# A hybrid decoder layer with 32 experts: products per pair of experts, a shorter routing chain, index sums split in three, a reordered end

## The chip, the cores and the metric

The kernel runs on one core of one Trainium2 chip. The metric is device time in microseconds (us), the median of the runs shown. One profiled execution of the same program gives the trace; its span is the time from its first to its last instruction.

## The reference

One layer, 512 tokens of width 1024, float32. A token mixer (attention and a pooling branch) comes first; it is not touched by the change. Then the routed feed-forward:

```python
g_logits = (t @ w_router_g) + b_router_g              # 4 groups, top 1
e_logits = ((t @ w_router_e) + b_router_e)            # 8 experts in the group, top 2
expert_id = g_idx * EXPERTS_PER_GROUP + e_idx
combine = einsum('tk,tke->te', e_w, one_hot(expert_id, N_EXPERTS))
...
    a = jnp.einsum('td,edf->tef', t, w1[g])           # 1024 -> 256
    b = jnp.einsum('td,edf->tef', t, w3[g])
    hid = jax.nn.silu(a) * b * combine[:, g, :, None]
    out = out + jnp.einsum('tef,efd->td', hid, w2[g]) # 256 -> 1024
```

Each of the 512 tokens picks 2 of 32 experts. Each expert has three matrices of 1 MB (w1, w3, w2).

## The kernel before, in words

**Engines and queues.** TensorE, VectorE, ScalarE and GpSimd run lists of instructions written out by hand, with semaphores between them. Loads of weights are all in SP's queue, in order; gathers and scatters of rows are in GpSimd's (POOL's).

**Up to the routing.** Projections and attention, then `project()` per token tile, `h2_transposes(t)`, and `router(t)`, which gives 36 logits per token. Between them `keep_warm(n, b)` issues n products nobody reads. VectorE takes the best group and the best two experts as one-hots (`oh1`, `oh2`); `maskm` is their sum. TensorE adds up `maskm` over tokens, so that PSUM bank 7 holds every token's rank within each expert and the counts. VectorE copies counts (`cnt`) and ranks (`rk`), makes `rm` = (rank + 1) x mask, and `one_hot(g, ts)` compares `rm` with 1 to 64: a matrix (`place`) that puts each token into a slot, 64 slots per expert, two experts (a pair) per 128 partitions. `slot_sums(g)` multiplies it with token numbers on TensorE; `indices(g)` turns the sums into row numbers, `gidx` for the gather and `sidx` for the scatter. There are two index groups: pairs 0 and 1, and pairs 2 to 15.

**A pair's work.** POOL gathers 128 rows of 4 KB (a number beyond the table skips an empty slot). `gather_transposes(q)` puts them into bank 0 and 1, `modulate_gathered(q)` scales them (VectorE four of eight blocks, ScalarE four) into `xgT`. `gate_up(n)` multiplies one expert's 64 slots with w1 and w3, its eight blocks of depth alternating between two halves of a bank. ScalarE copies the bank (L1206), `fold_halves(n)` adds the halves by products with `fold` and so also transposes them, ScalarE takes the tanh, VectorE forms the hidden values (`hidden`, two operations), and `down(n)` multiplies both experts of a pair with w2 into banks 6 and 7. `drain_y(q)` scales the result; POOL scatters it to a table in HBM (`y_d`).

**Order.** TensorE's `step(n)`: fold of n - 1, `gate_up(n)`, on even n `down(n - 2)`, then transposes of a coming pair. A ring of six experts holds weights: SP's `load13(e, s)` waits for `ab_done` (an expert's gate_up) of the expert six before, `load2` for `y_done` of the pair three before, all in one queue. 17 of the 18 first loads are issued before the routing ends; the w2 of expert 5 waits for the second index sums, since a `place` tile lies in its slot.

**The end.** The last two pairs (`LAST`; `STORED` = 14) are not scattered. `drain_last` scales them, `y_high` (ScalarE) and `y_low` (VectorE) split them into two parts, and `spread(q, n)` multiplies a slot-to-token matrix (`spreadT`) with them into the eight output tiles n. SP loads the stored rows (4 transfers of 1 MB, `rows_of`) once all scatters have landed; `add_stored(t)` adds a token tile's two rows to the residual (two linked VectorE operations of 128x1024), and L1765 adds each of the eight spread tiles. Then SP writes it out in eight pieces. `overflow_counts()` and what belongs to it serve experts with more than 64 tokens.

## Time and profile before

| | |
|---|---|
| runs | 661.02, 660.89, 656.96 us; median 660.89 us |
| profiled execution | 655.55 us |
| its span | 653.8 us, 7874 instructions |
| mean granted TensorE clock | 0.978 |
| TensorE / VectorE / ScalarE / POOL busy | 92% / 46% / 26% / 15% |
| HBM traffic | 165.36 MB read, 15.74 MB written |

The profile names an instruction by its engine (PE is TensorE, PEld its weight loads, DVE VectorE, ACT ScalarE, SPq and POOLq issue transfers), its line in the kernel, and the tiles written and read. Times are us from the first instruction. A granted clock of 1.00 is 2.4 GHz, 0.50 is 1.2 GHz. A float32 product stands as two instructions. Instructions on one engine overlap a little, so that a next one starts before the end shown for the last.

### The profile page before, as it was taken

The page shows a single profiled execution, that of the slowest core. Times are in us where ns is not written, and L with a number is a line of the kernel's source. Part 1 is how long each engine was busy: PE and PEld are TensorE (multiplying, and loading weights), DVE is VectorE, ACT ScalarE, POOL GpSimd, SP SyncE. Part 2 cuts the span into 40 slices and gives each one's busy share as a digit, 9 for nine tenths or more (in the row PEclk, how much of TensorE's full clock was granted, in tenths as well). Part 3 has the DMA queues.
Part 4 walks back from the last instruction along what each step waited for, and adds up shares of the span by engine and source line. Part 5 has one row for each costly group of instructions (what it writes and reads, how often), then busy time and mean ns, then how long its engine had stood idle before and what let it go on. Part 6 is the DMA issues. An engine that isn't in the chain of part 4 may idle for free.

```text
span 653.8 us, 7874 instructions
## 1 busy us (share of the span) xinstructions
PE 599.4 (92%) x3008; PEld 358.0 (55%) x3008; DVE 303.9 (46%) x607; ACT 168.6 (26%) x368; POOL 97.0 (15%) x136
## 2 busy tenths in 40 slices
PE   2699799999999999999999989999999988899785
PEld 0444486877676667754788745444445433344333
DVE  0228986446666564238424474322323222236167
ACT  3025022244334434242103202222223121112010
POOL 2022241079200000000001021211111111100000
PEclk9799899999999999999999999999999999899899
DMA  8994844321763306060755754899999999999963
GB/s 313 398 355 185 336 163 161 129 69 60 266 249 127 132 18 240 15 243 2 309 219 212 292 228 186 341 418 420 419 421 420 418 421 418 420 420 422 385 259 129
DMA packets 41498, 173.85 MB, mean 266 GB/s; under 512 B 6268, under 2 KB 6332, under 8 KB 28660
## 3 DMA queue, kind: packets, MB, share of 16 engines
q1 hardware_dynamic: 34128, 159.40, 61.5%
q0 software_dynamic: 5744, 12.84, 5.4%
q10 hardware_dynamic: 1588, 1.10, 0.5%
q8 instruction: 25, 0.41, 0.3%
q14 instruction: 13, 0.11, 0.0%
HBM read 165.36 MB, written 15.74 MB: 277 GB/s over the span
## 4 chain that ended last, share of the span: by engine, by line
PE 65%; DMA 17%; issue 6%; DVE 6%; POOL 3%; SPq 2%; ACTq 1%; ACT 1%; DVEq 0%; POOLq 0%
DMA arena<-in_w_dram 13%; PE bank L922 11%; PE bank L645 6%; PE bank L647 6%; PE bank L646 6%; PE bank L954 5%; PE bank L735 4%; POOL ss L1887 3%; DMA qkg<-in_k_norm_dram 2%; PE bank L827 2%; PE bank L937 2%; PE bank L829 2%; PE bank L828 2%; PE bank L767 2%; PE bank L669 2%
## 5 line engine op out<-in xcount | busy, mean ns | idle before, releaser
L922 PE MATMUL bank<-arena,hT 128*64 128x512 f32 x352 | 86.9, 635 | 9.2 <-DMA arena<-in_w_dram 7.9
L645 PE MATMUL bank<-hT_high,w_in_parts 128*128 128x512 f32 x160 | 66.3, 414 | 0.0
L647 PE MATMUL bank<-hT_high,w_in_parts 128*128 128x512 f32 x160 | 62.7, 392 | 0.0
L646 PE MATMUL bank<-hT_low,w_in_parts 128*128 128x512 f32 x160 | 62.4, 390 | 0.0
L922 PEld LDWEIGHTS bank<-arena,hT 128*64 128x64 f32 x352 | 24.7, 144 | 51.3 <-issue 41.8
L1206 ACT COPY probs<-bank 128x512 f32<-128x512 f32 x32 | 18.8, 587 | 120.3 <-PE bank L922 120.3
L1616 DVE TENSOR_SCALAR hT<-bank,ab 128x128 f32<-128x128 f32 x64 | 21.9, 405 | 45.4 <-PE bank L907 45.4
L954 PE MATMUL bank<-arena,g1b 128*64 128x512 f32 x176 | 39.7, 593 | 2.6 <-DVE g1b L1631 2.6
L937 PEld LDWEIGHTS bank<-fold,probs 128*128 128x128 f32 x256 | 32.6, 196 | 16.0 <-issue 11.4
L922 PE MATMUL bank<-late,hT 128*64 128x512 f32 x160 | 36.5, 598 | 3.9 <-DMA late<-in_w_dram 3.9
L1643 DVE TENSOR_TENSOR acc<-bank,g2b 128x512 f32<-128x512 f32 x18 | 11.6, 686 | 60.2 <-PE bank L954 60.2
L937 PE MATMUL bank<-fold,probs 128*128 128x64 f32 x256 | 35.4, 281 | 2.0 <-ACT probs L1206 2.0
L1371 DVE TENSOR_REDUCE st<-bank 128x2 f32<-128x256 f32 (+3 forms) x16 | 13.2, 825 | 45.1 <-PE bank L671 45.1
L647 PEld LDWEIGHTS bank<-hT_high,w_in_parts 128*128 128x128 f32 x160 | 30.0, 188 | 6.7
L646 PEld LDWEIGHTS bank<-hT_low,w_in_parts 128*128 128x128 f32 x160 | 30.2, 189 | 5.8 <-issue 0.5
L645 PEld LDWEIGHTS bank<-hT_high,w_in_parts 128*128 128x128 f32 x160 | 30.1, 188 | 5.7 <-issue 0.7
L1918 POOL DMA_INDIRECT hT<-xn_scratch,gidx x16 | 18.0, 1126 | 84.4 <-DVE gidx L1579 37.7
L1197 ACT ACTIVATE hT<-bank,ab 128x128 f32<-128x128 f32 x64 | 24.1, 457 | 23.6 <-PE bank L907 23.6
L638 PE MATMUL bank<-w_in_chunk_high,hT_high 128*128 128x512 f32 x64 | 26.8, 419 | 2.6 <-issue 2.6
L634 PE MATMUL bank<-arena,hT 128*128 128x512 f32 x64 | 28.0, 593 | 0.3 <-DVE hT L1324 0.3
L954 PEld LDWEIGHTS bank<-arena,g1b 128*64 128x64 f32 x176 | 12.8, 137 | 27.3 <-issue 24.3
L735 PE MATMUL bank<-arena 128*128 128x512 f32 x64 | 27.6, 592 | 0.0
(286 smaller groups left out, 999.5 us busy)
## 6 DMA issues: line engine op xcount, KB each, us to landing
arena<-in_w_dram SPq DMA_DIRECT2D x66, 1024.0 KB, 22.9
late<-in_w_dram SPq DMA_DIRECT2D x30, 1024.0 KB, 24.2
late<-in_w_ada_dram SPq DMA_DIRECT2D x6, 2048.0 KB, 12.8
arena<-in_w_ada_dram SPq DMA_DIRECT2D x5, 2048.0 KB, 8.9
arena<-in_w_in_dram SPq DMA_DIRECT2D x4, 2048.0 KB, 11.0
late<-in_w_in_dram SPq DMA_DIRECT2D x4, 2048.0 KB, 16.7
y_scratch<-arena POOLq DMA_DIRECT2D x1, 4096.0 KB, 17.7
late<-in_w_out_dram SPq DMA_DIRECT2D x2, 2048.0 KB, 7.9
```

Source lines behind the costliest of these rows:

```text
L634: last = mm(bank[:, u % 2, :], hT[:, k, m:m + P], w[:, k, :], start=k == 0, stop=k == 7)
L638: mm(bank[:, u % 2, :], hH[:, k, m:m + P], cH[:, k, :], start=k == 0, stop=False)
L645: mm(bank[:, b, :], wH[:, b, k, :], hH[:, k, :], start=k == 0, stop=False)
L646: mm(bank[:, b, :], wH[:, b, k, :], hL[:, k, :], start=False, stop=False)
L647: last = mm(bank[:, b, :], wL[:, b, k, :], hH[:, k, :], start=False, stop=k == 7)
L735: last = mm(bank[:, b, :], wu[:, kk, P * m:P * (m + 1)], attnT[:, kk, :], start=kk == 0, stop=kk == HP - 1)
L922: last = mm(bank[r, 2 + n % 2, :].rearrange("p (w f) -> p w f", w=2), xgT[n // 2 % 2][:, k, SLOTS * (n % 2):SLOTS * (n % 2 + 1)], w13[s][: ...
L937: last = mm(bank[:, 4 + n % 2, SLOTS * (2 * w + ft):SLOTS * (2 * w + ft + 1)], absb[:, n % 2, F * w + ft:F * (w + 1):FT], fold[:, :], star ...
L954: last = mm(bank[SLOTS * x:SLOTS * (x + 1), 6 + h, :], hid[:, x, ft, :], w2s[s][:, ft, CH * h:CH * (h + 1)], start=ft == 0, stop=ft == FT - 1)
L1197: last = sc.activation(xgT[q % 2][:, k, :], bank[:, 1, P * (k % 4):P * (k % 4 + 1)], ACT.Identity, bias=ab2[:, 1, k:k + 1], scale=ab2[:, 0 ...
L1616: last = v.tensor_scalar(xgT[q % 2][:, k, :], bank[:, k // 4, P * (k % 4):P * (k % 4 + 1)], ab2[:, 0, k:k + 1], ab2[:, 1, k:k + 1], ALU.mu ...
L1887: g.tensor_tensor(ss[:, u % 2, 1, :], ss[:, u % 2, 0, :], nhalf[:, :], ALU.pow).then_inc(qk_rstd, 1)
```

## The change

- **Products per pair.** `gate_up(q)` takes both experts of a pair, one in each half of the bank, over all eight blocks; the halves need no folding. Tanh and the two hidden products are on 128x256, and two transposes and one ScalarE copy replace copies and folds. Chunks of w1 and w3 are released per pair.
- **Order on TensorE.** `step(q)`: `gate_up(q)` with the transposes of hidden values of q - 1 inside, transposes of rows of q + 1, `down(q - 1)`.
- **Routing.** Ranks are used straight from PSUM; the copies `cnt` and `rk` come after the first one-hots. Even experts have (rank + 1) x mask, odd ones (64 - rank) x mask, so an odd expert's tokens fill slots from 64 downwards. Token numbers carry the offset of skipped rows (`tokb`), which leaves one operation from sums to `gidx`. `router(TT - 2)` moves ahead of the last `h2_transposes`; one keep-warm product stands there instead of three.
- **Index groups.** Three: pairs 0 and 1; 2 and 3; 4 to 15. The third group's sums move into the second pair's gate_up. The w2 of expert 5 no longer waits.
- **The end.** `add_stored(0)` comes before the last drains and the other three among the output additions. The last pair's halves are drained, split and spread one by one.

```diff
-        IDX_GROUPS = [range(0, 2), range(2, PAIRS)]
+        IDX_GROUPS = [range(0, 2), range(2, 4), range(4, PAIRS)]
...
# sync
             def load_pair(e):
+                sp.wait_ge(ab_done, e // 2 + 1 - RING // 2)
                 for j in range(2):
-                    sp.wait_ge(ab_done, e + j + 1 - RING)
                     load13(e + j, (e + j) % RING)
...
-            sp.wait_ge(ab_done, 1)
-            load13(RING, 0)
-            sp.wait_ge(idx_psum, 2)
             load2(5, 5)
-            sp.wait_ge(ab_done, 2)
-            load13(RING + 1, 1)
-            sp.wait_ge(y_done, 1)
-            load2(RING, 0)
-            load2(RING + 1, 1)
-            for e in range(RING + 2, E, 2):
+            for e in range(RING, E, 2):
                 load_pair(e)
...
# tensor
-            keep_warm(3, 7)
+            router(TT - 2)
             h2_transposes(TT - 1)
-            router(TT - 2)
+            keep_warm(1, 7)
             router(TT - 1)
...
             slot_sums(0)
-            keep_warm(7, 5)
+            keep_warm(3, 5)
+            slot_sums(1)
+            keep_warm(4, 5)
...
                 for k in range(KT):
+                    for x, s in enumerate(slots):
+                        last = mm(bank[SLOTS * x:SLOTS * (x + 1), 2 + q % 2, :].rearrange("p (w f) -> p w f", w=2),
+                                  xgT[q % 2][:, k, SLOTS * x:SLOTS * (x + 1)], w13[s][:, :, k, :],
+                                  start=k == 0, stop=k == KT - 1)
+                    if q == 0 and k == 2:
+                        gather_transposes(1)
+                    if q == 1 and k < 3:
+                        slot_sums(2, IDX_GROUPS[2][4 * k:4 * k + 4])
+                    if 1 <= q < PAIRS - 1 and k == 3:
+                        hidden_transposes(q - 1)
...
+            def step(q):
+                if q == PAIRS - 1:
+                    hidden_transposes(q - 1)
+                    down(q - 1)
+                    gate_up(q)
+                    return
+                gate_up(q)
+                if q >= 1:
+                    gather_transposes(q + 1)
+                    down(q - 1)
...
+            for n in range(2):
                 spread(STORED, n)
+            hidden_transposes(PAIRS - 1)
+            spread(STORED, 2)
+            down(PAIRS - 1)
+            for n in range(3, 6):
                 spread(STORED, n)
+            for h in range(2):
+                pe.wait_ge(y_last, h + 1)
+                spread(STORED, 6 + h)
+                pe.wait_ge(yL_ready, 2 + h)
+                for n in range(TT * h, TT * (h + 1)):
+                    spread(PAIRS - 1, n)
...
# vector
             dve.wait_ge(rank_ready, 1)
-            link(v.tensor_copy(cnt, bank[:, 7, 128:160]))
-            link(v.tensor_copy(rk.rearrange("p t e -> p (t e)"), bank[:, 7, 0:TT * E]))
-            link(v.scalar_tensor_tensor(out=rm.rearrange("p t e -> p (t e)"), in0=rk.rearrange("p t e -> p (t e)"),
-                                        scalar=1.0, in1=maskf.rearrange("p t e -> p (t e)"),
+            v.scalar_tensor_tensor(out=rm[:, :, ev], in0=ranks[:, :, ev], scalar=1.0, in1=maskf[:, :, ev],
+                                   op0=ALU.add, op1=ALU.mult)
+            link(v.scalar_tensor_tensor(out=rm[:, :, od], in0=ranks[:, :, od], scalar=-float(SLOTS), in1=maskf[:, :, od],
                                         op0=ALU.add, op1=ALU.mult))
...
-                dst, tmp = tokg[:, a:b], tok1[:, a:b]
-                link(v.tensor_tensor(tmp, slotv[:, a:b, 0], slotv[:, a:b, 1], ALU.add))
-                link(v.tensor_scalar(dst, tmp, 0.0, float(OUT_OF_BOUNDS), ALU.is_equal, ALU.mult))
-                link(v.scalar_tensor_tensor(out=dst, in0=dst, scalar=-1.0, in1=tmp, op0=ALU.add, op1=ALU.add))
-                v.tensor_copy(gidx[:, a:b], tokg[:, a:b]).then_inc(idx_ready, 1)
+                v.scalar_tensor_tensor(out=gidx[:, a:b], in0=slotv[:, a:b, 0], scalar=float(OUT_OF_BOUNDS),
+                                       in1=slotv[:, a:b, 1], op0=ALU.add, op1=ALU.add).then_inc(idx_ready, 1)
...
             one_hot(0, range(TT))
+            link(v.tensor_copy(cnt, bank[:, 7, 128:160]))
+            link(v.tensor_copy(rk, ranks))
             indices(0)
-            one_hot(1, range(0, 2))
+            one_hot(1, range(TT))
+            indices(1)
+            one_hot(2, range(0, 2))
...
             weights_of_last()
             modulate_gathered(0)
-            one_hot(1, range(2, TT))
-            indices(1)
-            weights_by_slot()
+            one_hot(2, range(2, TT))
+            modulate_gathered(1)
...
+                if q == 1:
+                    indices(2)
+                    weights_by_slot()
...
+                hidden(q)
+                if 1 <= q < PAIRS - 1:
+                    modulate_gathered(q + 1)
+                    drain_y(q - 1)
...
-            for t in range(2, TT):
-                dve.wait_ge(yg_loaded[t], 16)
-                add_stored(t)
-            drain_last(1)
+            dve.wait_ge(yg_loaded[0], 16)
+            add_stored(0)
+            for h in range(2):
+                drain_last(1, range(h, h + 1))
             for h in range(2):
                 y_low(1, h)
             for n in range(2 * TT):
                 t, w = n % TT, slice(CH * (n // TT), CH * (n // TT + 1))
+                if 1 <= n < TT:
+                    dve.wait_ge(yg_loaded[t], 16)
+                    add_stored(t)
                 dve.wait_ge(spread_done, n + 1)
                 v.tensor_tensor(xs[:, t, w], bank[:, n, :], xs[:, t, w], ALU.add).then_inc(out_ready, 1)
```

On POOL eight small iotas are added at the start (`tokb`). On ScalarE `step(q)` is the copy of hidden values of q - 1, the tanh of q, then its share of `modulate_gathered(q + 1)`.

## Rows read from the trace of the kernel before

**Rows 1.** The page: busy time, share of the span, instructions per engine.

```profile
PE 599.4 (92%) x3008; PEld 358.0 (55%) x3008; DVE 303.9 (46%) x607; ACT 168.6 (26%) x368; POOL 97.0 (15%) x136
```

**Rows 2.** Stretches: length, busy per engine, granted clock, DMA share, GB/s.

```profile
416.20:616.10 199.90, 187.49 (x977) 85.02 (x977) 61.49 (x179) 43.16 (x111) 26.87 (x27) 0.98 1.01 415
612.00:617.30 5.30, 2.33 (x12) 1.51 (x14) 0.58 (x2) 0.28 (x1) 0.00 (x0) 0.79 0.87 360
616.10:636.10 20.00, 17.70 (x72) 7.25 (x72) 8.84 (x12) 2.87 (x6) 0.00 (x0) 0.85 0.72 299
```

**Rows 3.** The chain that ended last: start, length, what.

```profile
504.06 30.98 DMA arena<-in_w_dram
```

**Rows 4.** The same chain, pieces of one pair in the middle.

```profile
417.24 0.89 PE bank L937 x8
418.13 3.58 PE bank L922 x16
427.27 3.43 PE bank L954 x16
```

**Rows 5.** Timeline, VectorE in routing: start, length, line, tiles, idle before.

```profile
379.70 0.19 DVE L1554 COPY route<-bank 128x32 f32<-128x32 f32 x1 [0.98 <-PE bank L872]
380.58 1.43 DVE L1565 TENSOR_TENSOR hT<-acc,iotas 128x256 bf16<-128x256 f32 x4
382.66 0.17 DVE L1574 COPY slotv<-bank 128x8 f32<-128x8 f32 x1 [0.65 <-PE bank L883]
383.45 0.17 DVE L1579 CAST gidx<-acc 128x2 int32<-128x2 f32 x1
383.88 2.03 DVE L1565 TENSOR_TENSOR probs<-acc,iotas 128x1792 bf16<-128x1792 f32 x1
387.76 0.16 DVE L1701 TENSOR_REDUCE acc<-acc 128x4 f32<-128x16 f32 x1
391.40 1.36 DVE L1616 TENSOR_SCALAR hT<-bank,ab 128x128 f32<-128x128 f32 x4 [0.89 <-PE bank L907]
```

**Rows 6.** Timeline, TensorE at the first pair.

```profile
390.17 1.11 PE L907 MATMUL bank<-ident,hT 128*128 128x128 f32 x8 [1.44 <-DMA hT<-xn_scratch,gidx]
393.04 3.65 PE L922 MATMUL bank<-arena,hT 128*64 128x512 f32 x16
```

**Rows 7.** Timeline, SP's queue: issues of weights, then of stored rows.

```profile
396.73 0.33 SPq L519 DMA_DIRECT2D arena<-in_w_dram  x1
416.19 0.81 SPq L523 DMA_DIRECT2D arena<-in_w_dram  x2
617.33 2.03 SPq L574 DMA_DIRECT2D arena<-y_scratch  x4
```

**Rows 8.** Timeline, TensorE at the last pairs.

```profile
599.52 3.65 PE L922 MATMUL bank<-late,hT 128*64 128x512 f32 x16 [0.99 <-DMA late<-in_w_dram]
603.01 3.60 PE L954 MATMUL bank<-arena,g1b 128*64 128x512 f32 x16
616.10 6.54 PE L922 MATMUL bank<-arena,hT 128*64 128x512 f32 x16 [2.97 <-DMA arena<-in_w_dram]
```

**Rows 9.** Timeline, VectorE at the end.

```profile
631.11 5.24 DVE L1669 SCALAR_TENSOR_TENSOR xs<-arena,cw,xs 128x1024 f32<-128x1024 f32 x4
642.19 1.41 DVE L1652 SCALAR_TENSOR_TENSOR probs<-bank,ones,g2b 128x512 f32<-128x512 f32 x2
643.62 1.36 DVE L1662 TENSOR_TENSOR y_parts<-probs,y_parts 128x512 fp32r<-128x512 f32 x2
645.34 4.88 DVE L1765 TENSOR_TENSOR xs<-bank,xs 128x512 f32<-128x512 f32 x8 [0.36 <-PE bank L970]
```

**Rows 10.** Timeline, POOL: issue of the gather of pair 4.

```profile
418.01 0.99 POOL L1918 DMA_INDIRECT hT<-xn_scratch,gidx  x1 [9.06 <-DVE probs L1643]
```

**Rows 11.** The page's DMA issues: tiles, count, size each, median us to landing.

```profile
out_dram<-xs SPq DMA_DIRECT2D x8, 256.0 KB, 2.7
```

**Rows 12.** Waits: engine and line, what released it, us, times, longest.

```profile
POOL st L1875 <- DVE st L1290: 10.4, 1, 10.4
```

More of the change, by code:

```diff
@@ L245, in hybrid_trunk @@
         maskm, oh2b = (work(TT * E // 2).bitcast(BF16).rearrange("p (t e) -> p t e", t=TT) for _ in range(2))
-        tok1, tokg = (work(PAIRS) for _ in range(2))
+        tokg = work(PAIRS)
         work = worker(route[:, :], ROUTE)
@@ new lines, in hidden_transposes, with down @@
+            def hidden_transposes(q):
+                pe.wait_ge(hs_ready, q + 1)
+                if q >= 2:
+                    pe.wait_ge(hid_ready, q - 1)
+                for ft in range(FT):
+                    last = nc.tensor.transpose(bank[:, 4 + q % 2, P * ft:P * (ft + 1)], hs[q % 2][:, ft:F:FT],
+                                               ident[:, :])
+                last.then_inc(hT_done, 1)
+            def down(q):
+                slots = [(2 * q + x) % RING for x in range(2)]
+                pe.wait_ge(hid_ready, q + 1)
+                if q == 0:
+                    pe.wait_ge(cws_ready, 1)
+                for s in slots:
+                    pe.wait_ge(w2_loaded[s], 16 * (2 * q // RING + 1))
+                if q >= 1:
+                    pe.wait_ge(y_drained, q)
+                for h in range(2):
+                    for ft in range(FT):
@@ L1677, in near_end @@
                 counts.append(overflow_count(dve))
-                for h in range(2):
-                    y_low(0, h)
                 dve.wait_ge(tok_iota, 1)
@@ L1710, in _ @@
             modulate_gathered(0)
-            one_hot(1, range(2, TT))
-            indices(1)
-            weights_by_slot()
+            one_hot(2, range(2, TT))
+            modulate_gathered(1)
             def overflow_counts():
```

200 lines of the change are left out of this document (88 added, 112 removed).

## The prediction

> **What bounds the kernel now.** I read the page first: TensorE is busy 92% of the span [rows 1], which looks like the bound. Cut into stages it is not one. From 416.2 to 616.1 us the DMA engines are busy 1.01 of the time at 415 GB/s [rows 2]: they carry the experts' weights, and nothing that TensorE does can make that stretch shorter. The chain says so for its second half: three long pieces are transfers of weights, of 28 to 31 us (the first is shown) [rows 3]; before 504 the chain runs through TensorE only because the ring still holds chunks that landed early. So a pair's time on TensorE matters in three places: up to the moment at which SP may keep the queue full (416.19), in what is late when the last chunks land, and after them.
>
> Three moments carry the sum. SP issues the first chunk (1 MB) for a used slot at 396.73 and, with waits between, five by 416.19; from then on, with down() of the first pair done, the queue stays full [rows 7]. 17 were loaded before, so 74 of 96 chunks, 77.6 MB, remain. At 616.10 the last chunk that TensorE waits for has landed [rows 8]. From 631 to 650.2 VectorE works nearly without a break [rows 9], and 3.6 us of output transfer follow up to 653.8. The profiled execution is 655.55 us, 1.75 more than its span; the median of the runs, 660.89, is 5.3 above that. I sum on the span and add the difference to the median.
>
> **A. The start of the stream.** Routing first, from the moment the ranks are in PSUM (379.70). Now three linked operations stand there before the one-hots start at 380.58, 0.88 us; after, two operations of half the width straight from PSUM, some 0.4 (0.3 to 0.6). The four one-hots (1.43) stay, TensorE's sums too (0.65). From the copy of the sums (382.66) to the end of the cast (383.45 + 0.17) four linked steps lie, 0.96; after, the copy and one operation, 0.37. So the gather leaves some 1.1 us earlier (0.8 to 1.3) [rows 5]. The copies of counts and ranks that moved (0.5) fit into the wait of 0.65 for the sums.
>
> That gain is not kept, because modulate_gathered(0) stands in the same queue behind new work. Counted from 379.70, VectorE reaches: indices(0) done at 3.25; one_hot(1), four of 128x256, at 4.7; then a wait for slot_sums(1), which stand behind six keep-warm instructions on TensorE (0.45 each: 3.58 / 16 for two side by side [rows 4], doubled), until 5.7; indices(1), 0.9, at 6.6; two one-hots of 128x1536, which by 2.03 for 1792 elements and 0.36 for 256 cost 1.74 each, at 10.1; the weights' chain, 387.76 to 390.51 now, 2.75, at 12.85; the four modulations, 1.36, at 14.2 [rows 5]. Transposes of the first pair would be ready at 10.4 (390.17 + 1.11, less 1.1) and wait. Now the first gate_up starts at 393.04, 13.3 after the ranks [rows 6]; after, at 14.3: **+1.0**. If the wait for the sums vanishes, 0; if the one-hots cost 2.0 each, +1.5. The router's new order puts two warm matmuls less, but router(2) now waits for its own modulation: unknown, taken at +0.2, and by the price of what goes, four such instructions, at most 1.8 either way.
>
> From the first gate_up to the end of the first down() the path is now 23.1 us (393.04 to SP's release at 416.19). After: gate_up of a pair 2 x 3.58, transposes 1.1 inside, the second gate_up 7.2 with 12 pairs' sums inside, two transposes 0.3, transposes 1.1, down 3.4: 20.2 and the sums. Those of 14 pairs now take what the 23.1 leaves after three gate_ups (10.7), down 3.4, two folds 2.0, transposes 1.1 and waits of about 2.7: 3.2; of 12, 2.8: 23.0 [rows 4, 6]. The folds (0.9 to 1.1 an expert, eight instructions) are gone, but the pair is fully multiplied before its down(): nothing gained. SP's first load now waits for two experts, not one, but it has the same 22 chunks behind it when the queue fills; the earlier issue of the last w2 chunk (slot 5, no longer waiting for the sums) falls in idle DMA time. So the stream fills 1.2 us later. Against that, the gather of pair 4, which goes out at 418.01 inside the stream [rows 10], should go at about 415, before it: its at most 0.5 MB are 0.3 to 1.2 us. Net **+0.5** (-1 to +2).
>
> **B. The stream.** Same bytes: 0. Pair-wise releases must not let it run dry: after 417 SP issues 6 MB, 15 us; the next batch comes after 7.4 + 1.1 + 3.4 = 12 us of TensorE. After that TensorE gains lead. Cover about 1 us once the transfer's start, some 2 us, is taken off. Two half-width rank operations and the reversed order of odd ranks cost nothing more (0.2 us on VectorE while it waits for the ranks), nor do POOL's eight added iotas at the start: it idles 10.4 us after them [rows 12].
>
> **C. The end.** w13 of expert 28 lands at 599.5 and that of 30 at 616.1: 16.6 us per pair [rows 8]. Two chunks at 415 GB/s take 5.0, with a share of the gathers 5.4, so expert 29 is complete at 605.0 and expert 31 at 621.4 (estimates). Now down(13) follows the gate_up of expert 28 and ends at 603.01 + 3.60 = 606.6; its drain, its scatter and the issue of the loads of stored rows end at 617.33, 10.7 later [rows 7, 8]. After, that down() stands behind gate_up of both 28 and 29 and behind the transposes: 605.5 + 7.4 + 1.1 + 3.5 = 617.5. TensorE then idles several us a pair, and where it idled 2.97 us before 616.10 its granted clock was 0.79 in the mean from 612 to 617.3, so in part at the lower of its levels, 1.2 instead of 2.4 GHz, and gate_up took 6.54 instead of 3.65, 2.9 more [rows 2, 8]; I take half of that, 1.5 (0 to 2.9): 619.0. Scatter and issue 10.7: 629.7. A first chunk of rows then needs 2.5 for 1 MB and 2.1 of fixed time (256 KB take 2.7 [rows 11]): 634.3. What was hidden behind the last weights is now ahead of add_stored(0).
>
> Meanwhile down(14) ends at 619.0 + 3.8 = 622.8, gate_up(15) at 630.0, and with some 2.2 us of tanh, two products, transposes and copy (estimate: four operations at a good half of the 0.7 of a 128x512 one [rows 9], and handing over), the last down() at 635.7: it is no longer what is late, and the first half's earlier drain (1.7 us) is hidden behind the rows too; without that cover it would be worth those 1.7.
>
> VectorE from 634.3: add_stored(0) is 5.24 / 2 = 2.6; drains 1.4; y_low 1.4; the first output addition 0.6; three times 2.6 + 0.6; four more additions 2.4 [rows 9]: 18.1, to 652.5, and 3.6 of output: 656.1. Before, two of the four add_stored were done while VectorE waited for the last gate_up, after, none. Bounds: down(13) at full clock and a scatter that is 1 us shorter, 654; at half clock, 657.5.
>
> **Sum:** 653.8 + 0.5 (A) + 0 (B) + 1.8 (C: 656.1 less the 0.5 of A is 655.6) = 656.1 for the span, +2.3. On the median: 660.89 + 2.3 = **663.2**.
>
> **Rivals.** (1) *TensorE was the bound.* For: 92% busy. Against: 415 GB/s for 200 us [rows 1, 2]. A pair costs 2 x 3.58 + 2 x 1.0 + 1.1 + 3.43 = 13.7 now [rows 4, 6] and 12.0 after; 16 pairs would give back 27 us: 634 on the median. Chance 0.05.
>
> (2) *Odd ranks downwards even out the DMA engines.* For: when w3 of expert 30 had landed (616.10), 4.2 MB were issued behind it, but from there to 636.1 only 299 GB/s x 20 us = 6.0 MB moved, of which 4.2 MB were stored rows: 1.8 MB were left, so 2.4 MB had overtaken it, and the engines were only 0.87 busy from 612 to 617.3 [rows 2]. Some engines are late by 2.4 MB / 415 GB/s = 5.8 us, and gathers of half-filled slots can do that. If the new order spreads them, every landing at the end is up to 5.8 earlier: 657.4, within 1%; with the lower end of A and C, 654. Against: no row tells which engine serves which slot. Chance 0.17, of which 0.05 under 654.
>
> The Trainium skill, DMA: Bandwidth & Descriptors, section The descriptor swizzle, gives one group of eight engines to partitions 0 to 63 and the other to 64 to 127, and by it a reversal among the odd expert's 64 slots would only mirror the load within its group and even out nothing: rival 2 would fall and the sum stand. No view here names an engine.
>
> (3) *The unevenness grows*, which is the other side of 2: the most filled slots of odd experts move onto engines that are slower or already late. As much again, +5.8, makes 669.0, 1.2% slower; it decides from 4.3 us of growth. Nothing in the rows speaks for it more than for the contrary. Chance 0.07. The same page, section Latency and other measured facts, reports engines 7 and 15 as usually slower, and by its swizzle the first ranks of odd experts would move from engine 8 to engine 15: it speaks for rival 3, without a price.
>
> (4) *The stream breaks after the first batch* (B): if the second pair's gate_up runs at the lower clock (+2.9 [rows 8]), the queue is empty for 2, and again a pair later; with half clock also at the end (+1.5) and A at its upper end (+1.5), 663.2 + 7 = 670. The gap decides it; for it speaks the margin of 1 us, against it that TensorE has no long wait before 504 [rows 3]. Chance 0.10.
>
> (5) *The stored rows come early enough* (full clock at 605, short scatter): then the last down() leads and the span is 653.9: 661. Chance 0.16, within 1%.
>
> The forecast itself: 0.45.
>
> **How the numbers follow.** Less than about 1% a measurement of this kernel cannot tell from no change; that is 654.3 to 667.5 here. Faster by more: rival 1 and the tail of 2, 0.10. Slower: 3, 4, 0.17. Within: 0.73. The range leaves out rival 1, 3's and 4's far ends: 654 to 668. Its middle is the forecast's own 659 to 666.
>
> **What would show it.** Right: the DMA at 415 GB/s from about 417 to 617 as before; the first gate_up some 14 us after the ranks, held by VectorE's one-hots and not by the gather; TensorE idle 3 to 5 us before each gate_up after about 470; no folds; the loads of stored rows issued near 630 and add_stored(0) waiting for them; VectorE then without a gap to the end. Wrong: last w13 chunk landing before 612 (rival 2) or after 620 (3, 4); a gap in the DMA near 430 (4); VectorE waiting for the last down() instead of the rows (5); a steady gate_up that is no longer 7.2 us a pair would overthrow the price of a pair.

## The result, and the profile after

| | before | after |
|---|---|---|
| median of the runs, us | 658.9 (19 runs, 655.1 to 661.9) | 663.4 (19 runs, 660.2 to 669.1) |
| profiled execution, us | 655.55 | 667.15 |
| its span, us | 653.8 | 665.4 |

The ratio is 1.0087 (95% interval 1.0064 to 1.0109): 4.5 us more by the medians, 5.7 by the ratio. That is slower, and under the 1% that was taken as the bound of "no change". The forecast was 663.2 within 654 to 668, and 2.3 us above before. The range and the sign hold, at about twice the forecast difference; the way there is another.

The executions of each of the two kernels lie up to 6.8 and 8.9 us apart, and the two profiled ones lie near opposite ends of their ranges, so the 11.6 us between their spans are twice what the ratio shows. Cut at five moments the 11.6 are (landings are read from the semaphore events in the trace):

| stage (profiled executions, us) | before | after | difference |
|---|---|---|---|
| start to the end of the output projection | 361.35 | 364.88 | +3.5 |
| to the ranks in PSUM | 18.25 | 24.32 | +6.1 |
| to the first gate_up | 13.44 | 14.33 | +0.9 |
| to the full queue (SP issues the first w2 for a used slot) | 23.15 | 25.27 | +2.1 |
| to the landing of the last w13 (expert 31) | 205.09 | 203.93 | -1.2 |
| to the end | 32.51 | 32.64 | +0.1 |

The first line is no part of the change: the same code ended at 361.0 to 364.5 in the other profiled executions of this study. The rest of the loss lies between the projection and the full queue, and most of it in a stage for which the prediction had allowed 0.2 us.

The page after, busy time of the engines and the chain's shares by engine ([rows 1] before):

```profile
PE 591.6 (89%) x2780; PEld 341.1 (51%) x2780; DVE 298.8 (45%) x582; ACT 154.7 (23%) x336; POOL 96.1 (14%) x144
PE 74%; issue 10%; DVE 7%; DMA 5%; POOL 3%; ACTq 1%; ACT 1%; DVEq 0%; POOLq 0%
```

Stretches, with the columns of [rows 2] (length, busy per engine, granted clock, DMA share, GB/s): the stream, then the last w13's landing to the end.

```profile
429.00:616.10 187.10, 159.56 (x696) 58.67 (x692) 49.72 (x136) 27.16 (x72) 23.85 (x24) 0.93 1.01 416
632.70:665.40 32.70, 20.27 (x90) 10.18 (x86) 21.49 (x26) 3.14 (x6) 0.00 (x0) 0.85 0.55 215
```

The stream is what it was: DMA engines busy 1.01 of the time at 416 GB/s, before 1.01 at 415 [rows 2]. TensorE is busy 7.8 us less over the whole span, and the stream gets no shorter by it. The chain of the last to end, in the middle of the stream (start, length, what):

```profile
453.00 3.43 PE bank L918 x16
501.42 5.35 PE bank L918 x16
518.07 5.35 PE bank L918 x16
```

Each is the first half of a gate_up (four of the eight blocks of depth, both experts). Up to 453 they follow one another every 12.1 us, which is TensorE's own time for a pair; from 468 on every 15 to 17.6, which is the stream's: the two later ones shown begin 0.1 us after the last chunk of their pair has landed. In front of eight of these ten gate_ups TensorE waits 2.5 to 5.3 us, and in seven the first half then takes 5.0 to 6.4 us instead of 3.65.

The start of the stream and the stored rows, SP's queue ([rows 7] before: 396.73, 416.19, 617.33):

```profile
413.36 0.33 SPq L521 DMA_DIRECT2D arena<-in_w_dram  x1
428.80 0.81 SPq L525 DMA_DIRECT2D arena<-in_w_dram  x2
...
638.41 2.02 SPq L568 DMA_DIRECT2D arena<-y_scratch  x4
```

The end, on TensorE and on VectorE ([rows 8, 9] before):

```profile
601.80 4.97 PE L918 MATMUL bank<-arena,hT 128*64 128x512 f32 x16 [5.29 <-issue]
616.74 3.65 PE L918 MATMUL bank<-late,hT 128*64 128x512 f32 x16 [1.27 <-issue]
625.43 3.65 PE L953 MATMUL bank<-arena,g1b 128*64 128x512 f32 x16
634.02 7.07 PE L918 MATMUL bank<-arena,hT 128*64 128x512 f32 x32
643.43 3.65 PE L953 MATMUL bank<-arena,g1b 128*64 128x512 f32 x16
...
643.20 2.61 DVE L1691 SCALAR_TENSOR_TENSOR xs<-arena,cw,xs 128x1024 f32<-128x1024 f32 x2 [0.79 <-DMA arena<-y_scratch]
645.84 0.75 DVE L1674 SCALAR_TENSOR_TENSOR probs<-bank,ones,g2b 128x512 f32<-128x512 f32 x1
647.20 0.75 DVE L1674 SCALAR_TENSOR_TENSOR probs<-bank,ones,g2b 128x512 f32<-128x512 f32 x1 [0.61 <-PE bank L953]
659.35 3.08 DVE L1787 TENSOR_TENSOR xs<-bank,xs 128x512 f32<-128x512 f32 x5
```

gate_up(14) at 616.74, down(13) to 629.08 behind it, the rows asked for 9.3 us later at 638.41, add_stored(0) waiting for them until 643.20, and VectorE with hardly a pause to 662.4. So far it is the sequence that the prediction drew. But the wait for the rows is 0.79 us, and one drain later VectorE waits 0.61 us for the end of the last down() (643.43 + 3.65), which depends on no stored row. The rows could have landed 0.6 us later or any time earlier without moving the end: the last down() leads it, and the chain of the last to end runs through it. From the last landing on the new end costs 0.1 us more than the old one.

### The profile page after: what moved, and what is told of

It is laid out like the page before. It is cut to its first block, busy times and chain, and to the rows that moved or that the text cites. A ratio compares the mean times of both kernels' runs of the same rounds, so it can differ in the third digit from the quotient of the medians.

```text
span 665.4 us, 7283 instructions
## 1 busy us (share of the span) xinstructions
PE 591.6 (89%) x2780; PEld 341.1 (51%) x2780; DVE 298.8 (45%) x582; ACT 154.7 (23%) x336; POOL 96.1 (14%) x144
## 4 chain that ended last, share of the span: by engine, by line
PE 74%; issue 10%; DVE 7%; DMA 5%; POOL 3%; ACTq 1%; ACT 1%; DVEq 0%; POOLq 0%
PE bank L918 19%; PE bank L953 9%; PE bank L639 5%; PE bank L641 5%; PE bank L640 5%; PE bank L729 4%; POOL ss L1913 3%; DMA late<-in_w_in_dram 3%; PE bank L903 2%; DMA qkg<-in_k_norm_dram 2%; PE bank L761 2%; PE bank L821 2%; PE bank L823 2%; PE bank L822 2%; PE bank L663 2%
## 5 line engine op out<-in xcount | busy, mean ns | idle before, releaser
L918 PE MATMUL bank<-arena,hT 128*64 128x512 f32 x352 | 88.4, 647 | 19.6 <-issue 17.1
L1649 DVE SCALAR_TENSOR_TENSOR g1b<-g1b,bank 128x256 f32<-128x256 f32 x16 | 6.7, 421 | 129.8 <-ACT g1b L1210 129.8
L918 PEld LDWEIGHTS bank<-arena,hT 128*64 128x64 f32 x352 | 27.5, 147 | 69.5 <-issue 68.3
L918 PE MATMUL bank<-late,hT 128*64 128x512 f32 x160 | 42.4, 679 | 11.1 <-issue 11.1
L1944 POOL DMA_INDIRECT hT<-xn_scratch,gidx x16 | 16.5, 1029 | 155.5 <-PE bank L903 130.3
L1216 ACT COPY g1b<-bank 128x256 f32<-128x256 f32 x16 | 6.0, 373 | 130.8 <-PE bank L935 130.8
L918 PEld LDWEIGHTS bank<-late,hT 128*64 128x64 f32 x160 | 13.0, 155 | 36.3 <-issue 35.7
L628 PE MATMUL bank<-arena,hT 128*128 128x512 f32 x64 | 29.7, 623 | 0.3 <-DVE hT L1340 0.3
L634 PE MATMUL bank<-w_in_chunk_high,hT_low 128*128 128x512 f32 x64 | 25.6, 400 | 0.0
L633 PE MATMUL bank<-w_in_chunk_low,hT_high 128*128 128x512 f32 x64 | 25.5, 398 | 0.0
L1913 POOL TENSOR_TENSOR ss<-ss,nhalf 128x8 f32<-128x8 f32 x8 | 17.9, 2232 | 49.9 <-DVE ss L1364 49.9
## 6 DMA issues: line engine op xcount, KB each, us to landing
late<-in_w_in_dram SPq DMA_DIRECT2D x4, 2048.0 KB, 15.8
```

The source lines that it names most:

```text
L628: last = mm(bank[:, u % 2, :], hT[:, k, m:m + P], w[:, k, :], start=k == 0, stop=k == 7)
L633: mm(bank[:, u % 2, :], hH[:, k, m:m + P], cL[:, k, :], start=False, stop=False)
L634: last = mm(bank[:, u % 2, :], hL[:, k, m:m + P], cH[:, k, :], start=False, stop=k == 7)
L918: last = mm(bank[SLOTS * x:SLOTS * (x + 1), 2 + q % 2, :].rearrange("p (w f) -> p w f", w=2), xgT[q % 2][:, k, SLOTS * x:SLOTS * (x + 1)], ...
L1913: g.tensor_tensor(ss[:, u % 2, 1, :], ss[:, u % 2, 0, :], nhalf[:, :], ALU.pow).then_inc(qk_rstd, 1)
```

## Experiments

Differences to the changed kernel are taken through the ratios to the kernel before, which ran beside each of them (0.001 is 0.66 us). The intervals reach 1.4 to 3.5 us to either side, so runs less than some 2.5 us apart are not told apart. "Router stage" is the end of the projection to the ranks.

**1. The old router order in the changed kernel.** The clock was the suspect. TensorE in the router stage after:

```profile
369.05 3.60 PE L841 MATMUL bank<-wr,probs 128*128 128x36 f32 x16 [1.25 <-ACT probs L1180]
373.15 1.97 PE L832 MATMUL bank<-ident,hT 128*128 128x128 f32 x8
376.81 3.60 PE L841 MATMUL bank<-wr,probs 128*128 128x36 f32 x16
380.91 7.95 PE L761 MATMUL bank<-g2b,ident 128*128 128x512 f32 x12
```

router(2) waits 1.25 us for ScalarE's half of its input; the old order has keep_warm(3, 7) and the last transposes there, the former six instructions of 2.84 us together. Behind the wait most groups take nearly twice their time: 3.60 us for sixteen 36-column products.

```diff
-            router(TT - 2)
+            keep_warm(3, 7)
             h2_transposes(TT - 1)
-            keep_warm(1, 7)
+            router(TT - 2)
             router(TT - 1)
```

> The changed kernel with one part put back: before the last transposes of the second layer's input, TensorE again issues three keep-warm products, then the last transposes, router(2) and router(3) back to back; all else as changed. Theory (the new router order costs the time): in the changed kernel's profile TensorE waits 1.25 us for ScalarE in front of router(2) and is granted 0.5 of its clock for the 17 us after it, where the kernel before had 3.4 us of that; project's end to the ranks took 24.6 us there and 18.5 before. With the old order I expect the half-clock stretch back to 3 to 5 us, project's end to ranks at 18 to 19.5 us, and the whole 4 to 6 us below the changed kernel, so about 0.999 to 1.003 of the kernel before. Rival (the release of the ring by pairs and the end cost the time, and the slow clock before the ranks is hidden): no change against the changed kernel, 1.007 to 1.011 of the kernel before. Second rival (half): the low clock came from the shorter routing, not from the order; then the half-clock stretch stays and the time too.

Measured: 658.88 us, ratio 1.0008 (0.9981 to 1.0036), 5.2 us below the changed kernel. Its TensorE in the same stage, and the stage in windows, of before, after and this run:

```profile
368.18 1.87 PE L841 MATMUL bank<-wr,probs 128*128 128x36 f32 x16
370.32 1.98 PE L841 MATMUL bank<-wr,probs 128*128 128x36 f32 x16
372.56 7.11 PE L761 MATMUL bank<-g2b,ident 128*128 128x512 f32 x12
...
361.40:379.60 18.20, 18.20 (x103) 12.43 (x102) 10.68 (x39) 4.47 (x12) 0.55 (x1) 0.91 0.89 348
364.90:389.20 24.30, 23.05 (x99) 16.56 (x98) 10.76 (x40) 4.47 (x12) 0.55 (x1) 0.65 0.92 363
361.80:380.00 18.20, 18.20 (x103) 12.42 (x102) 10.76 (x40) 4.47 (x12) 0.55 (x1) 0.91 0.90 345
```

No wait, 1.87 and 1.98 us per router, and the stage at 18.25 us, to the hundredth that of before. The granted clock is 0.91 in the mean as before, 0.65 after: between the levels 1 and 0.5 that is 17 us of the 24.3 at 1.2 GHz after (0.35 x 2 x 24.3), and 3.3 us of 18.2 here. Both rivals of the expectation fall: the ring, the end and the shorter routing are all still there, and the loss is gone.

**2. The new router order in the kernel before.** The same lines, exchanged the other way.

> The kernel before with only the new order of the routers: router(2), the last transposes, one keep-warm product, router(3); all else as before. Theory (the order costs the time): the stretch at half clock grows from 3.4 to about 17 us, project's end to ranks from 18.5 to about 24 us, and the whole by 4 to 6 us, ratio 1.006 to 1.009. If the order is worth what the prediction took for it (0.2, at most 1.8 us): ratio 1.000 to 1.003.

Measured: 662.53 us, ratio 1.0075 (1.0048 to 1.0102), 4.9 us over the kernel before. The exchange, order and filler together, does the same harm without any of the other edits. In its profiled execution the stage took 21.4 us, not 24, at a clock of 0.76:

```profile
361.00:382.40 21.40, 19.95 (x100) 14.22 (x99) 10.69 (x39) 4.46 (x12) 0.55 (x1) 0.76 0.91 356
361.90:381.30 19.40, 17.77 (x105) 12.05 (x104) 10.76 (x40) 4.47 (x12) 0.55 (x1) 1.00 0.90 352
```

(The second row is the next run's.) Over the profiled executions of this study the stage took 18.2 to 18.3 us in the five with the old order, and with the new one (this filler aside) 20.5 to 21.4 in three and 24.0 to 24.3 in four; the wait of 1.24 to 1.25 us is in all seven, the time that TensorE then spends at 1.2 GHz is not the same (by the means of the clock 7 to 10 us, or 17). The four are those whose projection ended at 363.2 or later, the three at 362.0 or before; whether that belongs together stays open.

**3. The filler without the order.**

```diff
+            keep_warm(3, 7)
             router(TT - 2)
             h2_transposes(TT - 1)
             keep_warm(1, 7)
             router(TT - 1)
```

> The changed kernel with its new order of the routers, and the three keep-warm products of the kernel before put back in front of router(2); the one behind the last transposes stays. It tells the order from the filler that was dropped with it. If TensorE's 1.25 us without work in front of router(2) is what takes the clock: three products of 7 x 64 columns (about 1.9 us) fill it, the half-clock stretch falls to 3 to 5 us and the time by 4 to 6 us, as with the whole old order. If the order itself is what costs (router(3) then waits behind a keep-warm product and the narrow products stand apart): no gain, 0 to +1 us against the changed kernel.

Measured: 660.88 us, ratio 1.0052 (1.0024 to 1.0081), 2.3 us below the changed kernel: between the two expectations. The clock stayed at 1.00 in this stage (second row above), so with the filler (2.84 us in the trace, not the 1.9 of the expectation) the clock lasts over the wait. The stage is still 1.2 us longer than with the old order (19.47 against 18.25): router(3) now waits 0.83 us for ScalarE and the rank products 0.81 for VectorE, both later because the last transposes, and with them router(3), are. The intervals of this run overlap those of experiment 1 and of the changed kernel, so the split (filler about half, order the rest) is not shown by the times; the trace shows the clock.

**4. The first pair's rows scaled earlier on VectorE.** VectorE and TensorE of the changed kernel between gather and first gate_up:

```profile
395.66 1.76 DVE L1586 TENSOR_TENSOR probs<-acc,iotas 128x1536 bf16<-128x1536 f32 x1
397.34 1.75 DVE L1586 TENSOR_TENSOR acc<-acc,iotas 128x1536 bf16<-128x1536 f32 x1
399.00 0.16 DVE L1721 TENSOR_REDUCE acc<-acc 128x4 f32<-128x16 f32 x1
401.90 1.36 DVE L1641 TENSOR_SCALAR hT<-bank,ab 128x128 f32<-128x128 f32 x4
...
398.18 1.04 PE L903 MATMUL bank<-ident,hT 128*128 128x128 f32 x8
403.00:406.50 3.50, 2.97 (x8) 1.12 (x10) 3.50 (x3) 0.00 (x0) 0.00 (x0) 0.52 0.02 5
```

The transposes of the first pair end at 399.2; modulate_gathered(0) (L1641) comes 2.7 us later, behind one-hots and the weights' chain, and TensorE, 2.59 us idle, goes on at a granted clock of 0.52.

```diff
-            one_hot(2, range(0, 2))
+            one_hot(2, range(0, 1))
...
+            modulate_gathered(0)
+            one_hot(2, range(1, 2))
             dve.wait_ge(exp_out, 1)
...
-            modulate_gathered(0)
-            one_hot(2, range(2, TT))
             modulate_gathered(1)
+            one_hot(2, range(2, TT))
```

The edit also puts the second pair's scaling ahead of the last one-hots, which the heading leaves out.

> The changed kernel with one change of order on VectorE: the first pair's gathered rows are scaled (modulate_gathered(0)) behind the first tile of the one-hots of the third group, instead of behind two tiles of them and the sums of the routing weights. In the changed kernel the first gate_up starts 14.2 us after the ranks, its last 2.6 us idle for VectorE, and TensorE is granted half its clock for 3.4 us after that. Theory (the start of the stream sets the time): first gate_up about 2.6 to 3.5 us sooner (10.7 to 11.6 us after the ranks), TensorE idle less, and the whole 2.5 to 4.5 us below the changed kernel. Rival (the stream makes up for a late start, since it is bound by the weights' bytes and its first loads were issued before): 0 to -1 us.

Measured: 658.28 us, ratio 1.0025 (0.9993 to 1.0056), 4.1 us below the changed kernel. First gate_up 11.8 us after the ranks instead of 14.3, no pause before it:

```profile
392.18 1.37 DVE L1641 TENSOR_SCALAR hT<-bank,ab 128x128 f32<-128x128 f32 x4 [1.84 <-PE bank L903]
393.89 2.79 PE L918 MATMUL bank<-arena,hT 128*64 128x512 f32 x12
```

Twelve products in 2.79 us are full speed, and the queue was full 23.8 us after the first gate_up instead of 25.3: in the profiles 2.5 + 1.5 make the 4. The 1.5 is not lost each time, though: with the pause of 2.2 to 2.8 us in front of the first gate_up the full queue came 25.1 to 25.5 us after it in three executions (of the changed kernel and experiments 6 and 7) and 23.8 in four (experiments 1, 3, 9 and 11, three of them with the new router order).

**5. Both mended.** Edits 1 and 4 together.

> The changed kernel with two orders mended: the old order of the last routers with its three keep-warm products, and the first pair's gathered rows scaled ahead of the rest of VectorE's routing work. Alone they were worth 5.2 us and 4.1 us against the changed kernel (ratios 1.0008 and 1.0025 against 1.0087). If what they repair is two separate delays ahead of the stream (TensorE's clock until the ranks, VectorE's queue from the ranks to the first gate_up), the gains add: 8 to 9.5 us below the changed kernel, 0.993 to 0.997 of the kernel before. If both repair the same thing (a TensorE that is kept busy up to the stream), they overlap: 5 to 6 us, 0.999 to 1.002.

Measured: 656.81 us, ratio 1.0000 (0.9975 to 1.0025), 5.7 us below the changed kernel. The gains overlap, and this run is not told apart from experiment 1 alone. One reason is in the rows: in experiment 1's execution the first gate_up ran at full clock even behind its pause (23.8 us to the full queue), so there only 2.5 of the 4 were left for edit 4. In the profile the queue was full 3.2 us sooner than in experiment 1 and the last w13 landed 2.1 sooner, but the end came 0.1 sooner: here gate_up(14) waited 5.0 us for weights, ran its first half in 5.00 instead of 3.65 and with all that is queued behind it brought gate_up(15) to 623.67, where experiment 1 had it at 623.75. What the start gives back, the last two pairs on TensorE can take again.

**6. Ranks of odd experts upwards.**

```diff
-            link(v.scalar_tensor_tensor(out=maskf[:, :, od], in0=oh1[:, :, od], scalar=-1.0, in1=oh2[:, :, od],
-                                        op0=ALU.mult, op1=ALU.subtract))
+            link(v.scalar_tensor_tensor(out=maskf[:, :, od], in0=oh1[:, :, od], scalar=1.0, in1=oh2[:, :, od],
+                                        op0=ALU.mult, op1=ALU.add))
...
-            link(v.scalar_tensor_tensor(out=rm[:, :, od], in0=ranks[:, :, od], scalar=-float(SLOTS), in1=maskf[:, :, od],
+            link(v.scalar_tensor_tensor(out=rm[:, :, od], in0=ranks[:, :, od], scalar=1.0, in1=maskf[:, :, od],
```

> The changed kernel with the ranks of odd experts counted upwards again, with as many operations, so that the tokens of both experts of a pair fill their slots from the same end. It tells what the direction alone is worth: in both kernels the DMA engine that finishes first and the one that finishes last lie 16.4 us apart over the 32 landings of w13. Theory (the direction does nothing for the evenness of the DMA engines): within 1 us of the changed kernel, 1.006 to 1.011 of the kernel before, and the landings of a load as far apart as in both. Rival 2 of the prediction (downward ranks even out the engines): 4 to 6 us slower than the changed kernel. Rival 3 (they make them less even): 4 to 6 us faster.

Measured: 663.67 us, ratio 1.0084 (1.0052 to 1.0117), 0.2 us from the changed kernel. In the trace the first and the last engine's part of one expert's w13 land up to 16.5 us apart before, 16.5 after and 15.8 here. The direction is worth nothing that these times can tell, and far from the 4 to 6 us of rivals 2 and 3, which fall. The Trainium skill, DMA: Bandwidth & Descriptors, section The descriptor swizzle, gives partitions 64 to 127 to one group of eight engines, so that the reversal of an odd expert's slots stays within it. The unchanged spread agrees as far as it goes; no view here names an engine.

**7 and 8. Both kernels without w3 from expert 6 on**, 26 of the stream's MB; TensorE's instructions all stay.

```diff
-                sp.dma_start(w13[s][:, 1].rearrange("p k f -> p (k f)"), w3_v[e]).then_inc(w13_loaded[s], 16)
+                if e < RING:
+                    sp.dma_start(w13[s][:, 1].rearrange("p k f -> p (k f)"), w3_v[e]).then_inc(w13_loaded[s], 16)
...
-                    pe.wait_ge(w13_loaded[s], 32 * (2 * q // RING + 1))
+                    pe.wait_ge(w13_loaded[s], 32 + 16 * (2 * q // RING))
```

> The changed kernel without the loads of w3 for experts 6 to 31 (26 of 96 MB): their products run on what lies in the slot, so every instruction of TensorE stays and a third of the stream's bytes goes. It is read beside the kernel before with the same loads left out. Theory (both kernels are bound by the bytes of the weights from pair 3 on, and TensorE has slack): a pair needs 4.2 MB or about 10 us of the stream, so TensorE becomes the bound: 12.0 to 12.5 us a pair instead of 16.6, over 13 pairs 50 us less, to about 610 us; against 13.7 a pair in the kernel before, so the changed kernel becomes the faster of the two by 12 to 18 us. Rival 1 of the prediction (TensorE was the bound already): hardly any fall, under 10 us.

> The kernel before without the loads of w3 for experts 6 to 31, as in the run on the changed kernel (their products run on what lies in the slot). Theory (the stream's bytes were the bound): TensorE's 13.7 us a pair then sets the pace instead of 16.6, 13 pairs give 35 to 40 us, about 620 us. Rival 1 of the prediction (TensorE was the bound): 0 to 5 us less than before.

Measured: 619.51 us with the changed kernel (0.9434 of the kernel before), 639.55 with the kernel before (0.9719). Stretches, the changed kernel first, then down() of following pairs on TensorE, again the changed kernel first:

```profile
440.00:560.00 120.00, 120.00 (x578) 45.11 (x576) 36.67 (x98) 22.58 (x60) 19.19 (x19) 1.00 1.00 390
440.00:570.00 130.00, 130.00 (x690) 59.34 (x691) 36.19 (x96) 30.80 (x79) 19.19 (x19) 1.00 0.90 350
...
442.95 3.65 PE L954 MATMUL bank<-late,g1b 128*64 128x512 f32 x16
455.07 3.65 PE L954 MATMUL bank<-arena,g1b 128*64 128x512 f32 x16
...
540.87 3.60 PE L955 MATMUL bank<-arena,g1b 128*64 128x512 f32 x16
554.53 3.60 PE L955 MATMUL bank<-arena,g1b 128*64 128x512 f32 x16
```

TensorE is busy the whole time in both: 12.1 us a pair against 13.7. So the pair-wise products do what they say, and where TensorE sets the pace the changed kernel is 20.0 us faster. With all the bytes of the weights none of it shows in the time. The changed kernel came to 619.5 where about 610 was expected. For the kernel before I had expected 35 to 40 us less and 17 came: it runs at 13.7 a pair up to 535 anyway, from what landed early (its first wait for weights), so only five or six pairs have 2.9 us to win, not thirteen.

**9. The stored rows earlier.** down(13) ahead of gate_up(14), its drain first on VectorE, and two additions of stored rows ahead of hidden(15).

```diff
...
-                if q == PAIRS - 1:
+                if q >= PAIRS - 2:
                     hidden_transposes(q - 1)
                     down(q - 1)
                     gate_up(q)
+                    if q == PAIRS - 2:
+                        gather_transposes(q + 1)
                     return
...
+                    for t in range(2):
+                        dve.wait_ge(yg_loaded[t], 16)
+                        add_stored(t)
+                if q == PAIRS - 2:
+                    drain_y(q - 1)
                 hidden(q)
...
```

> The changed kernel with its end in another order. TensorE runs the second products of the last stored pair, down(13), ahead of gate_up(14) instead of behind it, VectorE drains them first, and adds two of the four tiles of stored rows before the last pair's hidden values instead of behind them. In the changed kernel down(13) ends at 629.1, the stored rows are asked for at 638.4 and VectorE works from 643.2 to 662.4 with 2 us of pauses. Theory (the stored rows and VectorE's queue behind them set the end, as the prediction says): down(13) ends near 621, the rows are asked for near 630 and land from 635; 5.2 us of additions move ahead of 642 and the end comes 3 to 5 us sooner. Rival (the last down() leads: it ends 18 us before the last output lands, and gate_up(14), now 3 to 4 us later, pushes it back): 0 to +3 us.

Measured: 668.55 us, ratio 1.0157 (1.0113 to 1.0200): 4.6 us slower than the changed kernel, where the theory had 3 to 5 us less. SP, VectorE, TensorE:

```profile
628.44 1.86 SPq L568 DMA_DIRECT2D arena<-y_scratch  x4
638.94 5.25 DVE L1693 SCALAR_TENSOR_TENSOR xs<-arena,cw,xs 128x1024 f32<-128x1024 f32 x4 [3.71 <-DMA arena<-y_scratch]
645.15 0.70 PE L935 MATMUL bank<-ident,g1b 128*128 128x128 f32 x2 [5.41 <-DVE g1b L1654]
646.63 5.94 PE L953 MATMUL bank<-arena,g1b 128*64 128x512 f32 x16
```

The rows were asked for at 628.44, as expected, but landed at 638.9: 10.5 us, where they take 4.8 after (638.41 to 643.2). Behind the wait stood hidden(15), so TensorE was idle for 5.41 us and the last down() took 5.94 us instead of 3.65. What the end waits for is that down() (VectorE idles 5.35 us for its first half): putting rows in front of it is a loss.

**10. Both mended orders, down(13) first, the additions left where they were.**

> The two mended orders, and the last stored pair's down(13) ahead of gate_up(14), with the additions of stored rows left behind the last pair's hidden values (the early additions of the other run waited for rows that came 10.5 us after they were asked for, behind the last weights, and held the last down() up). In that run the last gate_up began 2.5 us sooner, counted from the ranks 3.6 us more, and the rows had landed 0.1 us before the hidden values could follow. So: 2 to 4 us below the run with the two mended orders alone, 0.988 to 0.993 of the kernel before. Rival (the stream's last weights and not the order set the last gate_up): 0 to 1 us.

Measured: 656.34 us, ratio 0.9988 (0.9966 to 1.0010): not told apart from the run with the two orders (1.0000), so the rival of this expectation holds. The rows were asked for 10.1 us sooner than there. The issue row (with the median time to landing), VectorE idle before hidden(15), and gate_up(15) here and in experiment 5:

```profile
615.83 2.56 SPq L568 DMA_DIRECT2D arena<-y_scratch  x4
arena<-y_scratch SPq DMA_DIRECT2D x4, 1024.0 KB, 16.0
630.87 0.42 DVE L1651 SCALAR_TENSOR_TENSOR g1b<-g1b,bank 128x256 f32<-128x256 f32 x1 [8.01 <-ACT g1b L1212]
...
621.75 8.67 PE L918 MATMUL bank<-arena,hT 128*64 128x512 f32 x32 [2.40 <-issue]
623.67 7.07 PE L918 MATMUL bank<-arena,hT 128*64 128x512 f32 x32
```

The end follows gate_up(15): it began 0.1 us after the last w13 had landed (621.66), behind a wait of 2.40 us, and took 8.67 us instead of 7.07, so it was done 0.3 us sooner than in experiment 5. Tanh, hidden(15) and the last down() come behind it, and in both runs the first rows had landed 1.3 to 2.6 us before VectorE was done with hidden(15). Of the 10.1 us the rows kept 1.6 (629.10 against 630.69). The last two w2 landed at 624.15 and 626.63, the rows at 629.10, 631.57, 634.03 and 636.49, one MB every 2.5 us in the order of issue: the rows stand behind the bytes of the weights, however early they are asked for. The last w13 landed 1.3 us later than in experiment 5, but expert 28's had already landed 0.7 later (600.0 against 599.3), before the rows were asked for; whether the rows delay weights is not shown. By its median this is the fastest kernel of the study that does the whole work, and no measurable gain on the kernel before.

**11. The last down() without halves** on VectorE's side (its drain of the first half waits for the whole product).

> The changed kernel with the halves of the last down() undone on VectorE's side: its drain of the first half waits for the whole of down(15). In the changed kernel that drain runs at 645.8, as soon as add_stored(0) ends, and down(15) ends at 647.1. Prediction's step: the earlier drain (1.7 us) is hidden behind the stored rows. Theory (VectorE is at that moment busy with rows that came late): 0.5 to 1.3 us slower than the changed kernel, not the whole 1.7 us. Rival (the halves carry the end): 1.7 us or more.

Measured: 664.21 us, ratio 1.0114 (1.0086 to 1.0141); the interval overlaps that of the changed kernel, 1.8 us are between the two. In the profile the last w13's landing to the end took 33.29 us instead of 32.64, 0.65 more. The size is the theory's, its reason is not: behind add_stored(0) VectorE then waited 1.53 us for the last down(), so it was not busy with late rows. The halves bring one drain forward, and that is worth about its 0.7 us; the times alone do not decide it.

## Why the prediction held, and where it did not

**What bounds the kernel.** Right. The stream ran at the same 416 GB/s, TensorE waited 2.5 to 5.3 us before most gate_ups from 468 on, and without 26 of the weights' chunks 20 us of TensorE's gain came to light. Rival 1 (TensorE the bound) would have needed that gain in the full kernel.

**A, the router order: the step that failed.** "Taken at +0.2", and bounded by the four keep-warm instructions that go, at most 1.8 us either way. It is 4.9 to 5.2 us by the runs that exchange it alone, and 2.2 to 6.1 in the profiled executions. The bound priced the removed instructions by their own time. What they did was to keep TensorE at work until router(2)'s input was there; without them it waits 1.25 us and then spends 7 to 17 us at 1.2 instead of 2.4 GHz, in a stage where everything is on the path to the stream. I had priced just such a loss at the end of the kernel (6.54 instead of 3.65 [rows 8]) and not looked for it here. The Trainium skill, TensorE: Matmul & The Clock Gate, section HAM oscillation — how this bites in real kernels, describes a kernel whose short groups of products with waits for loads between them run at half clock again and again. The rows shown under experiment 1 agree in kind only: the products are narrow, the wait is a single one of 1.25 us for ScalarE, and half clock follows.

**A, the rest.** The first gate_up 14.3 us after the ranks, held by VectorE's queue: measured 14.33, and experiment 4 shows the holder. The gather earlier by 1.1: POOL issues it 4.0 us after the ranks, before 5.0, and the first pair's transposes start 9.0 us after the ranks (389.2 to 398.18), before 10.6 [rows 6]. From the first gate_up to the full queue -0.1 was forecast; 23.8 against 23.15 is +0.65 at full clock, and +2.1 in the executions that lost the clock in the pause in front of gate_up. The stream -0.3 to -1.2 for the gather of pair 4: -0.8 (experiment 1) and -1.2; that gather goes out at 426.0 now, 2.8 ahead of the full queue, before 1.8 behind it [rows 10]. But over the profiled executions of the changed order with all weights this stretch took 203.2 to 206.1 us, so no run shows the term by itself. With the old router order (experiment 1 against before, profile to profile) these make +0.4, +0.9, +0.65, -0.8 and +0.2 at the end, together the 1.3 us between 655.1 and 653.8; the first is the execution's own.

**B.** Right: SP's batches lie 12.1 us apart and the DMA share reaches 1.01. Rival 4 (the stream breaks) falls.

**C, the end: the second step that failed.** The rows were to come late and to hold VectorE, and with it the end, for +1.8. They do come late, and add_stored(0) waits for them, but only 0.8 us, and the last down() ends later still: +0.1 after, +0.2 in experiment 1. There the prediction's two moments, rows at 634.3 and the last down() done at 635.7, came at 632.9 and 636.8. gate_up(14) ran at full clock behind a pause of 1.74 us (1.5 us of loss had been assumed), and drain, scatter and issue took 9.3 us instead of 10.7; against that gate_up(14) began 1.0 later than forecast (606.46). VectorE took 19.2 us instead of 18.1 from the first stored row to its last addition, 0.9 of it in waits for the last down() and what follows it. So rival 5 (chance 0.16) had the end right, with both of its conditions: full clock at gate_up(14) and a shorter way to the rows.

**The sum.** +0.5 (A), 0 (B) and +1.8 (C) gave +2.3; the runs show about +5 for the router order and, without it, 0.5 (interval -1.2 to +2.4). So the range held by luck: a term that was too small by 5 us stood beside one that was too large by 1.7. And one of my signs misled: "a last w13 chunk after 620" was to speak for rivals 3 and 4; it landed at 632.7 for neither reason. The sign could not have told them anyway, since the prediction's own sum has that chunk at 621.4, and before it landed at 621.3. A moment counted from the full queue (204 us, before 205) would have said at once that the loss lies ahead of that moment.

## What to carry to other kernels

Price a removed filler by what the engine does in its place: if a wait opens there, the work behind it can run at half clock, and the removal cost two to three times the filler's own 1.9 us here (four of six instructions of 2.84). In a kernel that is bound by a stream of bytes, a saving on an engine counts only up to the moment the queue is full and behind the last landing, and a transfer that is asked for earlier joins the queue behind them. Where two things end close together (here 0.6 us), look which of them an engine waits for last before calling one the bound. Count the signs of a prediction from such a moment, not from the start of the kernel.

## What the runs showed of the hardware

A wait of 1.25 us between narrow products was followed by 7 to 17 us at 1.2 GHz in the executions that had it, while TensorE came out of pauses of 1.27 and 1.74 us between 512-column products at full speed (616.74: 3.65 us) and of 2.5 to 5.3 us mostly at the lower clock (601.80: 4.97). A pause of 2.2 to 2.8 us in front of the first gate_up was followed by the lower clock in three executions and by full speed in four. How long the low clock lasted behind the same router instructions differed between executions, and the stage with it by nearly 4 us (20.5 to 24.3), almost as much as the change itself.

Stored rows asked for on SP's queue behind weights landed one MB every 2.5 us in the order of issue: 4.8 us after the request on an idle queue, 10.5 and 13.3 behind the last weights.
